# A hybrid decoder step on eight cores: cached values fetched earlier into other places, seven places for the retention value units, five split units of the stick-breaking projection, and late transfers issued by ScalarE

**Trace summary.** The page is one execution under the profiler, slowest core; times in us unless marked ns, Lnnn a source line. Parts: engine busy times, 40 slices in busy tenths (PEclk is TensorE's granted clock), DMA queues, the critical chain, the costliest instruction groups (busy, mean ns, idle before and its releaser), DMA issues.

```text
span 767.5 us, 10332 instructions; the slowest of 8 cores (757.9 to 767.5 us)
## 1 busy us (share of the span) xinstructions
PE 740.7 (97%) x4320; PEld 566.9 (74%) x4320; DVE 503.5 (66%) x507; ACT 388.8 (51%) x360; POOL 36.2 (5%) x48
## 2 busy tenths in 40 slices
PE   8989999999999999889999999999999999999996
PEld 7949877769999996445777777778999873465553
DVE  3978886751114567577777776754359964698886
ACT  5852355421121333576578876776345520466665
POOL 0300000030000002000000000101000000000000
PEclk9998999996998899999999999999999999999998
DMA  8995685665430508999678686747887889999992
GB/s 253 329 340 207 217 252 194 220 193 199 158 117 1 220 2 262 326 346 354 246 237 323 236 315 219 249 187 278 286 292 253 300 283 342 305 331 340 339 366 93
DMA packets 28643, 192.01 MB, mean 250 GB/s; under 512 B 3492, under 2 KB 4260, under 8 KB 6236
## 3 DMA queue, kind: packets, MB, share of 16 engines
q1 hardware_dynamic: 26524, 184.86, 70.2%
q0 software_dynamic: 1184, 4.20, 1.8%
q10 hardware_dynamic: 888, 2.29, 1.0%
HBM read 188.97 MB, written 2.36 MB: 249 GB/s over the span
## 4 chain that ended last, share of the span: by engine, by line
PE 75%; DMA 16%; DVE 4%; ACT 2%; DVEq 1%; SPq 1%; issue 0%; ACTq 0%
DMA RAW<-w_all 14%; PE PS L871 9%; PE PS L542 8%; PE PS L561 8%; PE PS L538 7%; PE PS L539 7%; PE PS L525 5%; PE PS L647 5%; PE PS L634 4%; PE PS L885 4%; PE PS L565 4%; DVE LOW L1264 2%; PE PS L943 2%; DMA XT<-xt 2%; PE PS L947 2%; PE PS L944 2%
## 5 line engine op out<-in xcount | busy, mean ns | idle before, releaser
L1264 DVE TENSOR_TENSOR LOW<-RAW,HIGH 128x2048 fp32r<-128x2048 f32 x135 | 307.0, 2290 | 69.6 <-ACT HIGH L1017 67.8
L1017 ACT ACTIVATE HIGH<-RAW 128x2048 fp32r<-128x2048 f32 x135 | 257.4, 1915 | 175.0 <-DMA RAW<-w_all 70.6
L538 PE MATMUL PS<-HIGH,OWNH 128*72 128x512 f32 x312 | 123.7, 397 | 5.3 <-ACT HIGH L1017 5.3
L539 PE MATMUL PS<-HIGH,OWNL 128*72 128x512 f32 x312 | 123.2, 395 | 0.0
L542 PE MATMUL PS<-LOW,OWNH 128*72 128x512 f32 x312 | 86.5, 399 | 3.7 <-DVE LOW L1264 3.4
L542 PEld LDWEIGHTS PS<-LOW,OWNH 128*72 128x72 f32 x312 | 43.2, 142 | 36.6 <-DVE LOW L1264 11.2
L538 PEld LDWEIGHTS PS<-HIGH,OWNH 128*72 128x72 f32 x312 | 44.2, 142 | 33.4 <-ACT HIGH L1017 5.1
L539 PEld LDWEIGHTS PS<-HIGH,OWNL 128*72 128x72 f32 x312 | 44.3, 142 | 26.0 <-issue 0.2
L561 PE MATMUL PS<-XGH,HIGH 128*128 128x260 f32 x224 | 48.2, 299 | 1.8 <-DVEq L1400 1.8
L561 PE MATMUL PS<-XGL,HIGH 128*128 128x260 f32 x224 | 47.3, 294 | 0.0
L1291 DVE TENSOR_TENSOR QPL<-PS,QPH 128x512 fp32r<-128x512 f32 x16 | 11.1, 692 | 49.3 <-ACT QPH L1051 49.3
(11 more groups left out here) (239 smaller groups left out, 1135.1 us busy)
## 6 DMA issues: line engine op xcount, KB each, us to landing
RAW<-w_all SPq DMA_DIRECT2D x160, 1024.0 KB, 9.0
XN<-xn SPq DMA_DIRECT2D x4, 1024.0 KB, 8.5
XT<-xt SPq DMA_DIRECT2D x3, 1040.0 KB, 18.1
RAW<-w_own SPq DMA_DIRECT2D x3, 1024.0 KB, 5.5
XT<-xt SPq DMA_DIRECT2D x2, 520.0 KB, 9.9
DEC<-decay_tab ACTq DMA_DIRECT2D x1, 1024.0 KB, 11.6
ST<-state SPq DMA_DIRECT2D x1, 1024.0 KB, 9.0
state_new<-ST SPq DMA_DIRECT2D x1, 1024.0 KB, 8.9
```

The source lines that it names most:

```text
L538: pe.matmul(bank[0:OWN, :], high[:, k0 + j, :], wh[:, cols], start=first and j == 0, stop=False)
L539: pe.matmul(bank[0:OWN, :], low[:, k0 + j, :], wh[:, cols], start=False, stop=False)
L1017: act.activation(high_part(n)[:, :], RAW[SLOT[u]][:, :], ACT.Copy).then_inc(S["hi_made"], 1)
L1264: dve.tensor_tensor(LOW[slot][:, :], RAW[slot][:, :], high_part(n)[:, :].bitcast(F32), ALU.subtract)\
```

**Old kernel.**

| what | value |
|---|---|
| median of 3 runs | 772.45 us |
| profiled execution, its time and the span of its slowest core (core 6) | 769.25 us, 767.5 us |
| PE busy (share of the span) | 740.7 us (97%) |
| DVE busy | 503.5 us (66%) |
| ACT busy | 388.8 us (51%) |
| low part of a unit on DVE (L1264), 135 times, mean | 2.29 us |
| high part of a unit on ACT (L1017), 135 times, mean | 1.92 us |
| HBM read over the span | 188.97 MB |
| a unit of weights, issue to landing, median of 160 | 9.0 us |

**Computes.**

```python
def merge_out(x, o_ret, g_ret, o_sb, g_sb, gate_r, gate_s, ret_gn_gain, w_ret_proj, w_sb_proj, w_out):
    o = o_ret.astype(jnp.float32)
    mu = jnp.mean(o, axis=-1, keepdims=True)
    var = jnp.mean(jnp.square(o - mu), axis=-1, keepdims=True)
    o = ((o - mu) * lax.rsqrt(var + EPS_GN)).reshape(B, T, W_RET_V) * ret_gn_gain.astype(jnp.float32)
    ret_branch = (o * jax.nn.silu(g_ret.astype(jnp.float32))).astype(x.dtype)
    sb_branch = (o_sb.reshape(B, T, W_SB) * jax.nn.silu(g_sb.astype(jnp.float32))).astype(x.dtype)
    merged = jax.nn.sigmoid(gate_r) * (ret_branch @ w_ret_proj) + jax.nn.sigmoid(gate_s) * (sb_branch @ w_sb_proj)
    return x + merged @ w_out

def sample_layer(...):
    xn = rmsnorm(x, norm_gain)
    rq, rk, rv, rg, sq, sk, sv, sg, gr, gs = project(xn, w_in)
    S_new, o_ret = retention_chunk(S_past, q, k, v)
    past_k = pool_k[page_table].reshape(B, past_len, H_SB, D_SB)
    past_v = pool_v[page_table].reshape(B, past_len, H_SB, D_SB)
    o_sb = stick_breaking(sq, keys, vals, pos, k_pos, sb_bias)
    h = merge_out(x, o_ret, rg, o_sb, sg, gr, gs, ret_gn_gain, w_ret_proj, w_sb_proj, w_out)
```

**Patch.** Five things. The cached values go to places X1 and X3 once the cached scores are made, instead of VC0 and VC1 once unit 40 is used; so the early gate units take place 2 for a raw unit instead of X1, and their high parts go to VC1, VC0 and XG0. From the own values and the retention values on, XG2 and X1 are raw places too (seven instead of five); for that VR moves to other partitions of ORET's region. The gain of the group norm is multiplied into the gate in the stage of the stick-breaking values. The last five of the eight WSB units are split. ScalarE issues the gain, the late outputs, XO, FG and half of y.

```diff
+U_WSB_SPLIT = U_WSB + 3
-SPLIT = [u for u in range(U_SV) if u not in WHOLE] + list(range(U_RV, U_WSB)) + list(range(U_WRET, UNITS))
+SPLIT = [u for u in range(U_SV) if u not in WHOLE] + list(range(U_RV, U_WSB)) + list(range(U_WSB_SPLIT, UNITS))
...
-GATE_HIGH = (X3, 2, XG0)
-GATE_FIRST = (X0, 3, X1, 1, X2, 0, XG1, XG2, XG3, ZE0)
+GATE_HIGH = (VC1, VC0, XG0)
+GATE_FIRST = (X0, 3, 2, 1, X2, 0, XG1, XG2, XG3, ZE0)
...
 AHEAD = {U_K[H]: (U_GATE, U_GATE + 1, U_GATE + 2)}
 QUEUE = [v for u in range(UNITS) if not U_GATE <= u < U_GATE + 3 for v in (*AHEAD.get(u, ()), u)]
...
-    return OUT0 + (u - U_WRET) % 3 if u >= U_WRET else None
+    return OUT0 + (u - U_WSB_SPLIT) % 3 if u >= U_WSB_SPLIT else None
...
-        return [1, X1, 0, X2, ZE0, 3, QT0]
+        return [1, 2, 0, X2, ZE0, 3, QT0]
...
     at = [0, 1, 2, 3, X3]
+    if u >= U_RVC:
+        at += [XG2]
+    if u >= U_RV + 2:
+        at += [X1]
...
-        VC = sb("VC", [P, KEYT, H, D], ap_at)
+        VC = [sb(f"VC{n}", [P, 2, H, D], at) for n, at in enumerate((xt_at + UNIT, xt_at + 3 * UNIT))]
...
         @block.sync
             def unit(u):
                 if AFTER[u] is not None:
                     sp.wait_ge(S["w_used"], AFTER[u] + 1)
...
-                if u == U_WRET:
-                    sp.wait_ge(S["sv_ev"], 1)
-                    sp.dma_start(v_sample, VS[NEW, :]).then_inc(S["vs_out"], 16)
-                    sp.wait_ge(S["sh_ev"], 1)
-                    sp.dma_start(state_head, SH[:, :]).then_inc(S["sh_out"], 16)
-                    sp.wait_ge(S["sn_ev"], H // 2)
-                    sp.dma_start(state_new, ST[:, :, :]).then_inc(S["sn_out"], 16)
...
         @block.tensor
                 for q in range(2):
-                    rows(PS[:, 4 + g, :], 4 * q, q == 0, q == 1, lambda k: BT[:, k, :])
-            pe.wait_ge(S["ret_lo"], 1)
+                    if 2 * g + q < U_WSB_SPLIT - U_WSB:
+                        rows(PS[:, 4 + g, :], 4 * q, q == 0, q == 1, lambda k: BT[:, k, :])
+                    else:
+                        pe.wait_ge(S["bt_lo"], 1)
+                        split_rows(PS[:, 4 + g, :], 4 * q, q == 0, q == 1, SBH, SBL)
+            pe.wait_ge(S["bt_lo"], 2)
...
         @block.scalar
             act.activation(RSG[0:OWN, :], RSG[0:OWN, :], ACT.Exp, scale=-0.5).then_inc(S["gn_rs"], 1)
+            act.wait_ge(S["sv_ev"], 1)
+            act.dma_start(v_sample, VS[NEW, :]).then_inc(S["last_out"], 16)
+            act.wait_ge(S["sh_ev"], 1)
+            act.dma_start(state_head, SH[:, :]).then_inc(S["last_out"], 16)
+            act.wait_ge(S["sn_ev"], H // 2)
+            act.dma_start(state_new, ST[:, :, :]).then_inc(S["last_out"], 16)
             act.wait_ge(S["w_used"], U_WSB)
+            act.activation(SBH[:, :, :], BT[:, :, :], ACT.Copy).then_inc(S["bt_hi"], 1)
+            for n in range(S_WSB, S_WRET):
+                high(n)
...
         @block.vector
+                if h == 5:
+                    dve.wait_ge(S["gn_in"], 16)
+                    dve.tensor_tensor(GATE[0:OWN, G_RG:G_SG], GATE[0:OWN, G_RG:G_SG], GAINB[0:OWN, :], ALU.mult)\
+                        .then_inc(S["ret_scaled"], 1)
...
             dve.drain().then_inc(S["gn_var"], 1)
+            dve.wait_ge(S["bt_hi"], 1)
+            dve.tensor_tensor(SBL[:, :, :], BT[:, :, :], SBH[:, :, :].bitcast(F32), ALU.subtract).then_inc(S["bt_lo"], 1)
+            low(S_WSB)
             dve.wait_ge(S["gn_rs"], 1)
             for h in range(H):
                 cols = slice(h * DV, (h + 1) * DV)
                 dve.tensor_scalar(ORET[0:OWN, cols], ORET[0:OWN, cols], MV[0:OWN, h, 0:1], RSG[0:OWN, h:h + 1],
                                   ALU.subtract, ALU.mult)
             dve.drain()
-            dve.wait_ge(S["gn_in"], 16)
-            dve.tensor_tensor(ORET[0:OWN, :], ORET[0:OWN, :], GAINB[0:OWN, :], ALU.mult)
-            dve.drain()
             dve.tensor_tensor(ORET[0:OWN, :], ORET[0:OWN, :], GATE[0:OWN, G_RG:G_SG], ALU.mult).then_inc(S["ret_branch"], 1)
+            low(S_WSB + 1)
+
+            for n in range(S_WSB + 2, S_WRET):
+                low(n)
...
         @block.gpsimd
-                    fetch(KCT, cache_kt, "keys_in")
-                if h == 7:
-                    pool.wait_ge(S["w_used"], U_GATE)
-                    fetch(VC, cache_v, "values_in")
+                    fetch(lambda c: KCT[:, c], cache_kt, "keys_in")
+                if h == 5:
+                    pool.wait_ge(S["zc_mm"], 1)
+                    fetch(lambda c: VC[c // 2][:, c % 2], cache_v, "values_in")
```

More of the change, by code:

```diff
@@ L99 @@
 WHOLE = U_Q[8:10] + [U_S + n for n in range(N_KT)]
-SPLIT = [u for u in range(U_SV) if u not in WHOLE] + list(range(U_RV, U_WSB)) + list(range(U_WRET, UNITS))
+SPLIT = [u for u in range(U_SV) if u not in WHOLE] + list(range(U_RV, U_WSB)) + list(range(U_WSB_SPLIT, UNITS))
 S_GATE = SPLIT.index(U_GATE)
 S_RV = S_GATE + N_GATE
-S_WRET = S_RV + N_RV
+S_WSB = S_RV + N_RV
+S_WRET = S_WSB + U_WRET - U_WSB_SPLIT
 S_WOUT = S_WRET + N_WRET
@@ L171, in raw_ring @@
         at += [HO0, HO1, HO2]
-    if u == U_WRET + 1:
-        return [XG2]
     if u >= U_WRET + 5:
-        at += [XG2, X1, GT1, XG1]
+        at += [GT1, XG1]
     return at
@@ L199 @@
 HO_LAST = max(u for u in range(UNITS) if SLOT[u] in (HO0, HO1, HO2))
-assert HO_LAST < U_WOUT
+assert HO_LAST < U_WRET + 4
 _KEEP = dict(ident=P, after=P, dec_new=H * TS, k_dec_new=H, q_dec=H * TS, mask_new=H * TS, k_dec=KEYT, own_head=H)
@@ L229, in build @@
         sem("keep_in", "early_in", "gain_in", "bias_in", "decay_in", "pages_in", "keys_in", "values_in",
-            "state_in", "gn_in", "xo_in", "fg_in", "k_out", "v_out", "vs_out", "sh_out", "sn_out", "y_out")
+            "state_in", "gn_in", "xo_in", "fg_in", "k_out", "v_out", "last_out", "ret_scaled", "y_out")
         sem(*[f"x_in{c}" for c in range(len(X_PIECES))], *[f"own_in{c}" for c in range(4)], *[f"raw_in{s}" for s in sorted(set(SLOT))],
@@ L242, in build @@
             "sh_ev", "rv_ev", "an_mm", "an_ev", "ro_mm", "ro_ev", "sn_mm", "sn_ev",
-            "sb_branch", "sb_back", "sb_bt", "gn_var", "gn_rs", "ret_branch", "ret_back", "ret_hi", "ret_lo",
+            "sb_branch", "sb_back", "sb_bt", "gn_var", "gn_rs", "ret_branch", "ret_back", "bt_hi", "bt_lo",
             "ws_ev", "wr_ev", "m_back", "m_hi", "m_lo", "h_made", "h_sq", "h_ssq", "h_rs", "h_gain", "y_made", "y_act")
@@ L270, in build @@
         ORET = sb("ORET", [P, H * DV], xg_at + 2048)
-        VR = sb("VR", [P, H * DV], xg_at + 4096)
+        VR = sb("VR", [P, H * DV], xg_at + 2048)
         OSB = sb("OSB", [P, H * D], xg_at + 6144)
@@ L355, in build @@
         BT = sb("BT", [P, H, OWN], mov_at + 3328)
+        SBH, SBL = (sb(n, [P, H, OWN], ap_at + 6656 + (2 * KT + i * H) * OWN, F32R) for i, n in enumerate(("SBH", "SBL")))
         assert 3328 + H * OWN <= KEYT * MOVW
@@ L397, in build @@
         NEW = slice(NP, OWN)
+        BY = slice(96, 96 + TS)
         def heads(ap):
@@ L425, in unit @@
                     sp.wait_ge(S["xs_made"], quarter)
-                if U_GATE <= u < U_LATE and SLOT[u] in (X0, X1):
+                if U_GATE <= u < U_LATE and SLOT[u] == X0:
                     sp.wait_ge(S["zc_mm"], 1)
@@ L446, in unit @@
                     sp.wait_ge(S["w_used"], U_GATE)
-                if u >= U_WRET and SLOT[u] == XG2:
-                    sp.wait_ge(S["sn_mm"], 4)
+                if u >= U_SV and SLOT[u] == XG2:
+                    sp.wait_ge(S["ax_mm"], KT)
+                if u >= U_RV and SLOT[u] == X1:
+                    sp.wait_ge(S["ret_scaled"], 1)
                 if u >= U_WRET and SLOT[u] == XG1:
                     sp.wait_ge(S["ret_back"], 1)
-                if u >= U_WRET and SLOT[u] in (X1, GT1):
+                if u >= U_WRET and SLOT[u] == GT1:
                     sp.wait_ge(S["ret_branch"], 1)
@@ L481, in _ @@
                     sp.wait_ge(S["w_used"], U_LATE)
+                    if c != 2:
+                        sp.wait_ge(S["cached_mm"], 1)
                     sp.dma_start(XN[:, 4 * c:4 * c + 4, :], xn[:, 4 * c:4 * c + 4, :]).then_inc(S[f"xn_in{c}"], 16)
@@ L488, in _ @@
                     sp.dma_start(ST[:, :, :], state).then_inc(S["state_in"], 16)
[L489 to L494, removed]
-                if u == U_WRET:
-                    sp.wait_ge(S["sv_ev"], 1)
-                    sp.dma_start(v_sample, VS[NEW, :]).then_inc(S["vs_out"], 16)
-                    sp.wait_ge(S["sh_ev"], 1)
-                    sp.dma_start(state_head, SH[:, :]).then_inc(S["sh_out"], 16)
-                    sp.wait_ge(S["sn_ev"], H // 2)
-                    sp.dma_start(state_new, ST[:, :, :]).then_inc(S["sn_out"], 16)
-            for g in (0, 2, 1, 3):
-                sp.wait_ge(S["y_made" if g < 2 else "y_act"], g % 2 + 1)
+            for g in range(2):
+                sp.wait_ge(S["y_made"], g + 1)
                 sp.dma_start(y[:, g * GW:(g + 1) * GW], HB[0:OWN, g * GW:(g + 1) * GW]).then_inc(S["y_out"], 16)
```

(45 more changed lines are left out.)

**Forecast.** PE was taken to bound the kernel (97% busy), with transfers limiting the early gates and DVE the group norm. The terms +1 +5 -2 = +4, and -0.5 for y, gave 776.0 us, range 770.0 to 780.0.

**Outcome.** The edit hardly moved the run time (+0.46%).

The changed kernel takes 775.55 us, median of 7 runs, against 770.99 us for the kernel before in the same measurement: a ratio of 1.0046, 95% interval 1.0025 to 1.0067. It is slower by nearly half a per cent.

What follows compares the result with a forecast made beforehand.

Steps and rivals of the forecast that it cites:

- The sign: Whole kernel: slower at chance 0.62, same 0.16, faster 0.22.
- the late key unit: Last keys: unit 40, issued near 276, lands near 283, leaving PE about 7.8 us of new idle time.
- Cached values out of the early gates: Early gates: 2.1 MB of cached values leave, 6.7 us at 313 GB/s; 7 us taken back with the clock.
- the front: Last keys and early gates together: 7.8 us new idle against 7 taken back, a cost of +1 us.
- Five split units: WSB stage: PE saves 3.5 us, but waits around the group norm move its end from 666.3 to 671.5: +5.
- The end: Behind WSB: extra places and the pause let transfers run ahead, giving back about 2 us of weight waits.
- Y from two queues: Output y: issuing it from two queues saves 0.5 us.
- The strongest other way: Unit 40 lands early, front gains 5 us; WSB keeps its 3 us PE saving, norm hidden: 764.5 us; faster 0.22.

**Why the prediction was right, and where some of its terms were not.**

The prediction was 776.0 us, slower, +3.5 us on the 772.45 that it started from; measured were 775.55 us against 770.99 in the same measurement, +3.5 us by the ratio of 1.0046. The sign holds, and so do the two causes of loss, the late key unit and the split projection units. Three terms were mis-sized. The late key unit and the early gates together came out dearer than forecast, by 1.4 to 4.7 us as profiled, and the stretch behind the projection 3 us cheaper. That the total came within half a microsecond is luck.

**The main cause: the last key unit is asked for too late.** The change gives unit 43, a gate unit, the place of unit 39, but still asks for it ahead of unit 40, the last key unit. SyncE issues in order, so it waits for unit 39 to be used and unit 40 waits with it. TensorE then had nothing to do for 7.4 to 9.7 us, by core. With only this order mended (two units ahead of unit 40 instead of three) the kernel took 763.57 us against 769.29 for the kernel before, a ratio of 0.9925 instead of 1.0046: this one wait turns a gain of 0.75% into a loss. The cached values were fetched early in that kernel too, so it isn't they that held unit 40 up.

**The idle time of this term was right, and its clock was left out.** The prediction had unit 40 land 7 us behind its issue and TensorE idle for 7.8 us. Over 28 cores of the four kernels profiled with this order the medians were 6.9 us to the landing and 7.5 us idle (9.05 and 9.7 on the worst core, core 6 of the changed kernel). What failed is the clock, which the sum put at nothing. On that core it was 1.00 when TensorE ran out of work and 0.50 when it started again, and over the 28 cores the high products of the unit took a median of 9.6 us instead of 7.73, 1.9 us more. Idle and clock together are 9.7 us in the median. The stretch from the start to the last key scores grew by 10.7 us in the profile of the changed kernel and by 8.2 to 8.9 us in the three other kernels with this order. The Trainium skill says in "TensorE: Matmul & The Clock Gate", Part 1, that an idle TensorE falls back to half of its 2.4 GHz and is let go again by activity. The trace agrees here: 0.50 from 274 to 286 us on that core, 1.00 again from 288. But idle time isn't all that brings the half clock: in the kernel before, the same core had 0.50 from 244 to 253 us with TensorE listed busy throughout.

**Cached values out of the early gates: right in mechanism, somewhat too large.** Forecast were 7 us back, clock included. The stretch from the last key scores to the first product with cached values went from 71.5 to 66.5 us, 5.0 back. With the values fetched late again, all else as in the kernel with the order mended, it was 71.8 against 66.1: 5.7 us for 2.1 MB, in a stretch where the DMA share was 0.99 before. With the key term the front cost +5.7 us in the medians of the changed kernel and +2.4 to +3.1 in the three others with the late unit, not +1.

**Five split units: right in mechanism and in size.** A split unit needs 2.8 us of TensorE and a whole one 3.5. But its parts come from ScalarE and VectorE, which are at the outputs and the group norm then. The prediction put the second low part near 661 us, 14.5 after the end of the norm's statistics at 646.5. It was ready at 661.8, 13.9 after theirs at 647.9. The stage from first to last unit grew by 4.9 us; forecast were 5. With all eight units whole the ratio fell from 1.0046 to 1.0016, and the stage was back at its length before. With the norm put ahead of the low parts the stage got 2 us shorter and the total did not measurably change. So the order on VectorE is a third of the loss; that the rest is the load itself is the likeliest reading, and no run separates it from ScalarE's three issues ahead of these units.

**The end was undersized.** Forecast were 2 us back behind the projection; measured were 5.0. The reason given was a pair, the extra places and the pause of TensorE. It is the places: with whole units and no such pause the last stretch was 96.6 us with seven places and 101.2 with five, which is the length before (101.3). The forecast gave no row for its 2 us; TensorE was listed idle for 2.3 of 94.0 us there on core 6 before. That list is too short a measure: a product is listed for 0.39 us and the next can begin after 0.23, so the first 0.16 us of a wait does not show. With five places 22 products of some 400 began late, which adds up to 3.3 us where the list has 1.5; with seven it was 0.1 us, and the same products took 89.5 us instead of 92.5.

**Y from two queues.** Forecast was 0.5 us. From the last product's start to the end of the span it took 7.6 to 8.1 us before and 7.5 to 7.6 after on cores 4 to 7; at most 0.6 us of it can be this. The Trainium skill, in "DMA: Bandwidth & Descriptors", "Issuing engines are not separate DMA queues", says that issuing from several engines only saves the issue time. No run here moved these issues alone.

**The strongest other way** was that unit 40 lands early and the norm hides, at 764.5 us. Neither happened. The first is what the mended order gave, a ratio of 0.9925 or some 767 us on the 772.45, with the projection's loss still in it.

Left open: in the three kernels without the late unit 40 the stretch to the last key scores was 281.9 to 282.6 us, 1 to 2 us below the kernel before. No run isolates that.

**What to carry to other kernels.**

When a buffer is given to another user, look at every transfer that stands behind its new user in the issuing queue: the wait for the place is paid by all of them, here by the one unit that TensorE needed next (7.4 to 9.7 us of wait, 1.2% of the kernel). A form of work that saves the busiest engine 0.7 us a unit but needs two others pays only where those two are free; read their timeline in that very stage. Look for places in the stage ahead of one in which the transfers are near full: here the DMA share behind was 0.90, TensorE lacked only 2 us there by its wait list, and two places more gave 4.6. Count the distances between starts, and not only the idle time, before you say what more places can give.

**What the runs showed of the hardware that was not expected.**

- Two transfers of 1 MB asked for 0.4 us apart on an idle queue: the second landed 6.8 to 9.05 us after its issue, in the median of 28 cores 6.9; one alone, in the kernel before, was read 4.8 us after its issue.
- After 9.7 us without work TensorE's granted clock was 0.50, and 0.80 on average over the next 15 us, though it was busy throughout. In the projection's stage a wait of 2.9 us was followed by products 0.43 us apart (half clock), and a second one of 3.1 us, some 10 us later, by a clock of 0.66 over 5 us.
- The clock was also at half with TensorE listed busy, in the kernel before on core 6, without any listed wait in the 44 us ahead of it (windows as above):

```profile
200.00:244.00 44.00, 44.00 (x336) 42.49 (x335) 14.72 (x20) 9.72 (x13) 0.00 (x0) 1.00 0.27 96
244.00:253.00 9.00, 9.00 (x44) 9.00 (x44) 0.42 (x1) 1.62 (x1) 0.00 (x0) 0.50 0.11 25
```

- A window that shows TensorE busy for 91.0 of 92.5 us at clock 1.00 can hold 1.5 us more of hidden waits: the same products took 89.5 us when the next unit was always ready.
